# Eviction of the first layer's output projection moved from DVE to ACT, with x added by an accumulating DMA of GpSimd

## The chip, the cores and the metric

The kernel runs on the 8 cores of one Trainium2 chip, one batch element of 2048 tokens per core, with no traffic between the cores. The metric is the device time of the slowest core in microseconds (us). Three runs of the kernel before gave 2263.27, 2264.97 and 2380.41 us, median 2264.97 us. Engines are called PE (TensorE matmul), PEld (its weight loads), DVE (VectorE), ACT (ScalarE), POOL (GpSimd) and SP (SyncE, which only issues DMAs here).

## What is computed

Two layers, each with three mixers side by side, between one input and one output projection:

```python
for i in range(DEPTH):                       # DEPTH = 2
    hdn = _rmsnorm(x, norm_w[i])             # x: (8, 2048, 1024) float32
    u = jnp.einsum('bld,de->ble', hdn, w_in[i])
    y_ssd, y_diff, y_na = ...                # SSD scan, differential attention, neighbourhood attention
    y = jnp.concatenate([y_ssd, y_diff, y_na], axis=-1)     # 2048 wide
    x = x + jnp.einsum('ble,ed->bld', y, w_out[i])
```

The change lies in the last line of the first layer, and in the RMSNorm of the second layer that reads its result.

## The kernel before

Each layer is a sequence of stages with a barrier of all engines between them: projections for the differential attention, that attention, projections for the neighbourhood attention, that attention, the convolution and states of the SSD mixer, and last the output stage (`mo_pe`, `mo_act`, `mo_dve`, `mo_pool`, `mo_sp`). Only the output stage is touched in substance.

The output stage walks in units. Unit u works on chunk u // 2 (128 tokens) and head group u % 2, 32 units in all (`NU`). Every engine runs a loop over u with its own hand-written order; semaphores are all that ties the loops together. In unit u:

- PE: a product with the entering state into bank 6 (L1900, called yo1 here); eight of the sixteen matmuls of an output half into bank 4 (L1882); the intra-chunk product Y (L1908, L1913); the second state product (L1917, yo2); in the first layer, for every second unit, eight transposes of a normalised tile (L1928); the other eight output matmuls (L1882); four small matmuls A for unit u + 2 (L1863); four transposes of the finished SSD output of unit u - 2 into bank 7 (L1945).
- DVE: L1974 (output half plus x), L1983, L1986, two copies L1991, L1998, two products L2006, and in the first layer, for every second unit, L2013, which scales a whole finished tile for the next norm.
- ACT: L2096 (the four transposes out of bank 7 into `S.yst`), L2076, two exponentials L2082, L2109, for every second unit L2113 (transposed normalised tile into `hdnT`), L2121, and for every second unit L2127 (sum of squares of a finished tile).
- POOL: L2023, sometimes a weight load L494, L2048 and L2051 (the norm's root), L2055, L2060, L2064, L2067.
- SP: the loads of a chunk, the load of x for the addition (L1844) and the store of a finished tile (L1848).

An output tile of 128 tokens is 1024 wide and is made in two halves n = 0 and 1, `out_half(u)`, from unit 5 on. There is one bank (bank 4) for it, so the first matmul of a half waits for the eviction of the half before (`o_add`):

```python
    if ks[0] == 0:
        if T + n >= 1:
            e.wait_ge(c.o_add, 2 * T + n)
```

The eviction (L1974) adds bank 4 and the loaded x tile into `O.ot`. `hdn_tile(u)` says which finished tile is normalised in unit u. The first ACT instruction of a unit waits for the PE transposes that close the unit before:

```python
        if 0 <= p < NU:
            e.wait_ge(c.m_tr, l * NU + p + 1)
```

After unit 31 the loops run on for the last output tiles; then the second layer's first projections begin (L528), whose weights in quarters 2 and 3 are loaded by POOL (L494) at the end of the stage.

Of the kernel before, what the change touches and what calls it, by code (L numbers as in the profile page):

```python
# [10 lines left out]
AF = mybir.ActivationFunctionType  # L11
# [320 lines left out]
def signals(c, stack):  # L332
# [31 lines left out]
    c.p_par, c.p_mm, c.p_dve, c.p_act, c.p_cs, c.p_wt = [sem("p_" + n) for n in ("par", "mm", "dve", "act", "cs", "wt")]  # L364
    c.c_halo, c.c_dg, c.c_use, c.c_pre, c.c_out, c.c_ev = [sem("c_" + n) for n in ("halo", "dg", "use", "pre", "out", "ev")]
    c.c_bias = sem("c_bias")
# [17 lines left out]
    c.o_y = [sem("o_y%d" % i) for i in range(2)]  # L384
    c.o_x = [sem("o_x%d" % i) for i in range(2)]
    c.o_st = [sem("o_st%d" % i) for i in range(2)]
    c.o_mm, c.o_add, c.o_sq, c.o_rs, c.o_hb, c.o_tr, c.o_T = [sem("o_" + n) for n in ("mm", "add", "sq", "rs", "hb", "tr", "T")]
# [427 lines left out]
def attn_V(c, e, l, i):  # L815
    D = c.D
    I0, B0 = l * NA_IT, l * NBLK
    h, kt, blk = i // 64, i % 16, i // 16
    e.wait_ge(c.a_P, I0 + i + 1)
    if i == 0:  # L820
        e.wait_ge(c.q_v, (2 * l + 1) * NT)
        e.wait_ge(c.q_g, (2 * l + 1) * NT)
        e.wait_ge(c.q_one, 4 * l + 1)
# [157 lines left out]
def na_S(c, e, l, n):  # L981
# [5 lines left out]
    if hh >= 1 and i == 0:  # L987
        e.wait_ge(c.q_one, 4 * (l + 1))
        e.wait_ge(c.n_q, 16 * (7 * l + hh))
# [456 lines left out]
def cv_pool(c, e, l):  # L1446
    S = c.S
    for b in range(2):
        e.memset(S.pre[b][:, 0:2], 0.0).then_inc(c.c_halo, 1)
        e.memset(S.pre[b][:, L + 2:L + 4], 0.0).then_inc(c.c_halo, 1)  # L1450
    for n in range(4, 7):
# [56 lines left out]
def cv_conv(c, e, l, n, i, T):  # L1508
# [3 lines left out]
    if i == 0:  # L1512
        if n == 0:
            e.wait_ge(c.c_halo, 4 * (l + 1))
        e.wait_ge(c.c_pre, 4 * (l * NCH + n + 1))
        e.wait_ge(c.c_dg, l * NCH + n + 1)
# [293 lines left out]
def mo_sp(c, e, l, xsrc, xdst):  # L1810
# [3 lines left out]
    for ci in range(NT + 5):  # L1814
# [21 lines left out]
        if 0 <= t < NT:  # L1836
            if t % 2 == 0:
                if t >= 4:
                    e.wait_ge(c.o_mm, 2 * (l * NT + t - 2))
                e.dma_start(out=O.yt[t // 2 % 2], in_=c.yT[l][1024:2048, t * 128:(t + 2) * 128].rearrange("(k p) t -> p k t", p=128)  # L1840
                            ).then_inc(c.o_y[t // 2 % 2], 16)
            if t >= 2:
                e.wait_ge(c.o_add, 2 * (l * NT + t - 1))
            e.dma_start(out=O.xt[t % 2], in_=xsrc[t * 128:(t + 1) * 128, :]).then_inc(c.o_x[t % 2], 16)  # L1844
        t = ci - 5
        if t >= 0:
            e.wait_ge(c.o_add, 2 * (l * NT + t + 1))
            e.dma_start(out=xdst[t * 128:(t + 1) * 128, :], in_=O.ot[t % 2]).then_inc(c.o_st[t % 2], 16)  # L1848
    for i in range(2):
        e.wait_ge(c.o_st[i], 16 * (l + 1) * 8)  # L1850


# [96 lines left out]
def hdn_tile(u):  # L1949

    m = u - LAG - 3
    return m // 2 if m >= 0 and m % 2 == 0 and m // 2 < NT else None


def mo_dve(c, e, l):
# [4 lines left out]
    for u in range(-1, NU + 9):  # L1960
        ci, g = u // 2, u % 2
        U = l * NU + u
        w = u + 1
        if out_half(u - 1):
            tt, n = out_half(u - 1)
            T = l * NT + tt
            if n == 0:
                e.wait_ge(c.o_x[tt % 2], 16 * (8 * l + tt // 2 + 1))
                if tt >= 2:
                    e.wait_ge(c.o_st[tt % 2], 16 * (8 * l + tt // 2))  # L1970
                    if fuse:
                        e.wait_ge(c.o_sq, tt - 1)
            e.wait_ge(c.o_mm, 2 * T + n + 1)
# [35 lines left out]
        if fuse and tt is not None:  # L2009
            e.wait_ge(c.o_rs, tt + 1)  # L2010
            if tt >= 2:
                e.wait_ge(c.o_tr, tt - 1)
            e.scalar_tensor_tensor(out=O.hb[tt % 2], in0=O.ot[tt % 2], scalar=O.ss[:, tt:tt + 1], in1=O.nwb,  # L2013
                                   op0=ALU.mult, op1=ALU.mult).then_inc(c.o_hb, 1)
# [12 lines left out]
def mo_pool(c, e, l):  # L2027
    S, O = c.S, c.O
    fuse = l + 1 < NL
    for u in range(-1, NU + 9):  # L2030
# [4 lines left out]
        if w < NU:  # L2035
            mo_t3(c, e, l, w)
        if fuse and u in (4, 8):
            load_qkvg(c, e, l + 1, C_DIFF, [(u - 4) // 4], True)
# [46 lines left out]
def mo_act(c, e, l):  # L2085
# [3 lines left out]
    for u in range(-1, NU + 10):  # L2089
        w = u + 1  # L2090
        p = u - 3
        if 0 <= p < NU:
            e.wait_ge(c.m_tr, l * NU + p + 1)
            if p >= 6:
                e.wait_ge(c.o_mm, 2 * (l * NT + (p - 6) // 2 + 1))
            e.activation(out=S.yst[p % 6], in_=c.bank(7).bitcast(BF16)[:, 0:512].rearrange("p (j t) -> p j t", t=128),  # L2096
                         func=AF.Copy).then_inc(c.m_ys, 1)
        if u + 2 < NU:
            mo_Xb(c, e, l, u + 2)
# [23 lines left out]
        if fuse and tt is not None:  # L2123
            e.wait_ge(c.o_add, 2 * (l * NT + tt + 1))
            if tt >= 1:
                e.wait_ge(c.o_sq, tt)
            e.activation(out=O.sqj, in_=O.ot[tt % 2], func=AF.Square, accum_out=O.ss[:, tt:tt + 1]).then_inc(c.o_sq, 1)  # L2127

# [84 lines left out]
def program_pool(c, e):  # L2213
# [3 lines left out]
    for l in range(NL):  # L2217
# [15 lines left out]
        for i in range(2):  # L2233
            if i == 1:
                e.wait_ge(c.q_one, 4 * l + 3)
            e.memset(c.Qz[i][(1 - i) * 64:(2 - i) * 64, :], 0.0).then_inc(c.q_one, 1)
# [110 lines left out]
```

## Time and profile before

| | |
|---|---|
| median of 3 runs | 2264.97 us |
| profiled execution, its own time | 2266.32 us |
| its span, slowest core (6) | 2264.7 us |
| spans of the other cores | 2241.3 to 2258.0 us |
| PE busy | 1986.5 us, 88% |
| DVE busy | 1366.9 us, 60% |
| ACT busy | 1499.0 us, 66% |
| POOL busy | 925.6 us, 41% |
| mean granted TensorE clock of that core | 0.949 |

The shares are means over all stages. The output stage of the first layer lies between about 943 and 1170 us of the span, that of the second between about 2045 us and the end. A busy matmul row is modelled to the end of its pipeline, so rows of PE overlap each other; starts are what is compared below.

### The profile page before, as it was taken

Reading aid. Unit: us, or ns where it says so; the run is one execution under the profiler, and the core shown is the slowest. Engines: PE = TensorE matmul, PEld = TensorE weight load, DVE = VectorE, ACT = ScalarE, POOL = GpSimd, SP = SyncE. Lnnn points to the kernel's source line nnn. Section 1 sums busy time; section 2 is a strip of 40 time slices with the busy share of each in tenths; the row PEclk is TensorE's granted clock in tenths of the full one; section 3 lists DMA queues with packets and bytes.
Section 4 is the critical chain, followed back from the end, with each engine's and each line's share of the span. In section 5 each row is a group of like instructions: output and inputs, shape, how many; then the busy total and the mean of one; then the engine's idle time right before and its main releaser. Section 6 shows DMA issues by size and latency. Waiting matters only on the chain.

```text
span 2264.7 us, 51029 instructions; the slowest of 8 cores (2241.3 to 2264.7 us)
## 1 busy us (share of the span) xinstructions
PE 1986.5 (88%) x16372; PEld 1102.9 (49%) x16372; DVE 1366.9 (60%) x2090; ACT 1499.0 (66%) x2266; POOL 925.6 (41%) x915
## 2 busy tenths in 40 slices
PE   2998999889988998588979999998998889885998
PEld 0455666545555465244434456664545555542443
DVE  2674445446699165688836644543567972666885
ACT  1568999746688466566733499995657865664663
POOL 2783011145412155278836710112452223444774
PEclk8999999989899999689999999998999999996999
DMA  9115000000754665497650050001008437745884
GB/s 185 50 37 78 11 11 9 33 8 6 138 165 132 128 158 153 156 258 231 208 116 1 1 80 12 11 9 36 1 8 189 160 112 132 174 125 175 256 262 149
DMA packets 199590, 235.74 MB, mean 104 GB/s; under 512 B 43036, under 2 KB 152604, under 8 KB 197288
## 3 DMA queue, kind: packets, MB, share of 16 engines
q1 hardware_dynamic: 148808, 199.84, 28.4%
q0 software_dynamic: 50528, 32.64, 11.4%
q8 instruction: 144, 2.36, 0.4%
q14 instruction: 110, 0.90, 0.1%
HBM read 185.65 MB, written 75.76 MB: 115 GB/s over the span
## 4 chain that ended last, share of the span: by engine, by line
PE 64%; issue 9%; DVE 8%; ACT 8%; DMA 6%; POOL 2%; POOLq 1%; ACTq 0%; DVEq 0%; SPq 0%; another core or an unknown queue 0%
PE psall L528 17%; PE psall L828 11%; PE psall L1504 6%; PE psall L811 6%; PE psall L1882 5%; DMA arena<-w_in 4%; PE psall L1530 3%; PE psall L1022 3%; ACT arena L869 2%; DVE arena L2006 2%; ACT arena L1112 2%; PE psall L996 2%; PE psall L1549 2%; PE psall L1523 2%; ACT psall L2082 1%
## 5 line engine op out<-in xcount | busy, mean ns | idle before, releaser
L528 PE MATMUL psall<-arena 128*128 128x512 bf16 x2048 | 474.0, 391 | 58.1 <-DMA arena<-w_in 36.1
L869 ACT ACTIVATE arena<-psall 128x1024 bf16<-128x1024 f32 x512 | 476.8, 1049 | 16.4 <-PE psall L811 15.2
L528 PEld LDWEIGHTS psall<-arena 128*128 128x128 bf16 x2048 | 201.1, 100 | 303.5 <-issue 89.0
L828 PE MATMUL psall<-arena 128*128 128x129 bf16 x4096 | 333.6, 223 | 10.0 <-DVE arena L900 5.5
L828 PEld LDWEIGHTS psall<-arena 128*128 128x128 bf16 x4096 | 236.4, 98 | 136.7 <-issue 132.2
L1882 PE MATMUL psall<-arena 128*128 128x512 bf16 x1024 | 243.9, 383 | 25.8 <-DVE arena L1974 23.0
L1140 DVE TENSOR_TENSOR arena<-arena 128x640 bf16<-128x640 f32 (+1 forms) x256 | 200.2, 817 | 32.0 <-ACT arena L1112 25.4
L811 PE MATMUL psall<-arena 64*128 64x512 bf16 x1024 | 201.5, 386 | 12.9 <-ACT arena L869 9.7
L1468 POOL TENSOR_TENSOR arena<-arena 128x512 bf16<-128x512 f32 x128 | 132.2, 1063 | 170.7 <-ACT arena L1621 131.7
L879 POOL TENSOR_SCALAR arena<-arena 128x4 f32<-128x4 f32 x32 | 15.4, 481 | 449.7 <-DVE arena L918 449.7
L727 POOL TENSOR_TENSOR arena<-arena 128x16 f32<-128x16 f32 x64 | 191.6, 2994 | 9.8 <-POOL arena L724 0.6
L1504 PE MATMUL psall<-arena 128*128 128x512 bf16 x768 | 180.2, 384 | 5.1 <-SPq L392 5.1
L1112 ACT ACTIVATE arena<-psall 128x640 f32<-128x640 f32 (+1 forms) x256 | 167.1, 682 | 22.8 <-PE psall L994 11.5
L601 ACT ACTIVATE arena<-psall 128x1024 f32<-128x1024 f32 x64 | 65.2, 1023 | 153.9 <-PE psall L528 123.8
L1882 PEld LDWEIGHTS psall<-arena 128*128 128x128 bf16 x1024 | 96.9, 98 | 139.1 <-issue 41.3
L1022 PE MATMUL psall<-arena 128*128 128x512 bf16 x512 | 156.6, 390 | 6.1 <-DMA arena<-w_in 5.0
L1163 POOL TENSOR_TENSOR arena<-arena 128x256 bf16<-128x256 f32 x64 | 56.8, 888 | 237.0 <-DVE arena L1153 237.0
L701 DVE TENSOR_REDUCE arena<-arena 128x16 f32<-128x1024 f32 x64 | 77.9, 1219 | 122.0 <-ACT arena L601 121.5
L900 DVE COPY arena<-psall 128x387 f32<-128x387 f32 (+1 forms) x96 | 43.6, 509 | 166.9 <-PE psall L828 166.9
L1698 DVE TENSOR_TENSOR psall<-psall,arena 128x256 f32<-128x256 f32 x224 | 86.2, 427 | 90.9 <-ACT arena L1639 89.2
L996 PE MATMUL psall<-arena 128*128 128x128 bf16 x1064 | 95.9, 219 | 37.5 <-ACT arena L1112 35.7
L672 DVE TENSOR_TENSOR arena<-psall,arena 128x1024 f32<-128x1024 f32 x64 | 78.1, 1220 | 81.0 <-POOL arena L727 81.0
(197 smaller groups left out, 3571.7 us busy)
## 6 DMA issues: line engine op xcount, KB each, us to landing
arena<-x SPq DMA_DIRECT2D x48, 512.0 KB, 5.9
arena<-na_tab SPq DMA_DIRECT2D x16, 1344.0 KB, 7.7
arena<-w_in POOLq DMA_DIRECT2D x20, 1024.0 KB, 20.7
sz_d<-arena SPq DMA_DIRECT2D x64, 256.0 KB, 2.3
xs_d<-arena SPq DMA_DIRECT2D x64, 256.0 KB, 3.4
arena<-xs_d SPq DMA_DIRECT2D x32, 512.0 KB, 4.4
arena<-s_d SPq DMA_DIRECT2D x64, 256.0 KB, 4.9
arena<-sz_d SPq DMA_DIRECT2D x32, 512.0 KB, 5.8
```

What stands on the lines that cost most here:

```text
L528: t = e.matmul(out, c.hdnT[:, k, tt * 128:(tt + 1) * 128], w, start=(k == 0), stop=(k == 7))
L727: e.tensor_tensor(out=ss, in0=ss, in1=bc(c.mhalf, [128, 16]), op=ALU.pow).then_inc(c.q_rs, 1)
L811: t = e.matmul(bank, D.qkT[pr, 4 + h, kt * 128:(kt + 1) * 128], D.qkT[pr, h, qb * 512:(qb + 1) * 512])
L828: t = e.matmul(c.bank(4 + bk)[:, off:off + 129], D.Pt[i % 3][:, a * 128:(a + 1) * 128], D.V[:, kt, h, :], start=(kt == 0 and off == 0), st ...
L869: e.activation(out=D.Pt[i % 3], in_=c.psall[:, (i % 2) * 1024:(i % 2 + 1) * 1024], func=AF.Exp).then_inc(c.a_P, 1)
L996: t = e.matmul(c.psall[:, o:o + 128], N.qkT[:, 4 + hh // 2, kcol], c.Qz[hh % 2][:, qcol])
L1022: t = e.matmul(z_bank(c, m), c.hdnT[:, k, tt * 128:(tt + 1) * 128], c.Wz[g][:, k, :], start=(k == 0), stop=(k == 7))
L1112: e.activation(out=N.Tb[n % 3][:, 0:nb * 128], in_=c.psall[:, (n % 2) * 1024:(n % 2) * 1024 + nb * 128], func=AF.Exp).then_inc(c.n_T, 1)
L1140: e.tensor_tensor(out=N.Pb[n % 3][:, 0:nb * 128], in0=N.Tb[n % 3][:, 0:nb * 128], in1=N.tab[hh % 2][:, base * 128:(base + nb) * 128], op=A ...
L1468: e.tensor_tensor(out=S.Xd[d][j][:, :, (x % 2) * 128:(x % 2) * 128 + 128].rearrange("p t (h c) -> p t h c", c=64), in0=S.xst[x % 3][:, 4 * ...
L1504: t = e.matmul(c.bank(tb % 2), cv_w(c, n)[:, k, :], c.hdnT[:, k, tb * 512:(tb + 1) * 512], start=(k == 0), stop=(k == 7))
L1882: t = e.matmul(c.bank(4), lhs, c.Wo[:, k, n * 512:(n + 1) * 512], start=(k == 0), stop=(k == 15))
```

## The change

In the first layer only (`fuse`):

- DVE no longer evicts bank 4. ACT copies each half out of it, as the second instruction of its unit, behind L2096. The copy adds nothing.
- x is no longer loaded into a tile of its own. Once both halves of a tile are in SBUF, POOL issues one DMA of 512 KB that adds x (read from HBM) into the tile. It does so in every second unit, right behind L2023, and waits for its last such DMA first.
- The store and the sum of squares wait for that DMA (`o_acc`) in place of the eviction.
- `hdn_tile` moves by one unit, so that sum of squares, root, scaling and transposes of a tile come one unit later on all engines.
- The finished tiles rotate over three buffers (`res_tile`), the third being the former x tile.
- The semaphore `c_halo` is merged into `q_one`, with the counts changed to match.

```diff
 def mo_sp(...)
+            if l + 1 == NL:
+                if t >= 2:
+                    e.wait_ge(c.o_add, 2 * (l * NT + t - 1))
+                e.dma_start(out=O.xt[t % 2], in_=xsrc[...]).then_inc(c.o_x[t % 2], 16)
         t = ci - 5
         if t >= 0:
+            if l + 1 == NL:
+                e.wait_ge(c.o_add, 2 * (l * NT + t + 1))
+            else:
+                e.wait_ge(c.o_acc, 16 * (t + 1))
+                if t >= 2:
+                    e.wait_ge(c.o_st[t % 2], 16 * (t // 2))
+            e.dma_start(out=xdst[...], in_=res_tile(c, l, t)).then_inc(c.o_st[t % 2], 16)
+def res_tile(c, l, t):
+    O = c.O
+    return O.ot[t % 2] if l + 1 == NL else (O.ot[0], O.ot[1], O.xt[0])[t % 3]
 def hdn_tile(u):
-    m = u - LAG - 3
+    m = u - LAG - 4
 def mo_dve(...)
-        if out_half(u - 1):
+        if out_half(u - 1) and not fuse:
 def mo_pool(...)
         if w < NU:
             mo_t3(c, e, l, w)
+        m = out_half(u - 1)
+        if fuse and m and m[1] == 1:
+            tt = m[0]
+            e.wait_ge(c.o_add, 2 * (l * NT + tt + 1))
+            if tt >= 1:
+                e.wait_ge(c.o_acc, 16 * tt)
+            e.dma_start(out=res_tile(c, l, tt), in_=c.x_in[tt * 128:(tt + 1) * 128, :],
+                        accum_op=ALU.add).then_inc(c.o_acc, 16)
 def mo_act(...)          # behind the activation L2096
+        if fuse and out_half(u - 1):
+            tt, n = out_half(u - 1)
+            T = l * NT + tt
+            if n == 0 and tt >= 3:
+                e.wait_ge(c.o_st[(tt - 3) % 2], 16 * ((tt - 3) // 2 + 1))
+                e.wait_ge(c.o_hb, tt - 2)
+            e.wait_ge(c.o_mm, 2 * T + n + 1)
+            e.activation(out=res_tile(c, l, tt)[:, n * 512:(n + 1) * 512], in_=c.bank(4), func=AF.Copy).then_inc(c.o_add, 1)
...
-            e.wait_ge(c.o_add, 2 * (l * NT + tt + 1))
+            e.wait_ge(c.o_acc, 16 * (tt + 1))
             if tt >= 1:
                 e.wait_ge(c.o_sq, tt)
-            e.activation(out=O.sqj, in_=O.ot[tt % 2], func=AF.Square, ...)
+            e.activation(out=O.sqj, in_=res_tile(c, l, tt), func=AF.Square, ...)
```

## Rows read from the trace of the kernel before

**Rows 1.** Windows, first and second output stage: PE, PEld, DVE, ACT, POOL, clock, DMA

```profile
1000.00:1030.00 30.00, 27.33 (x191) 12.86 (x190) 26.54 (x42) 22.36 (x43) 24.64 (x31) 1.00 0.90 258
2125.00:2155.00 30.00, 29.02 (x188) 12.94 (x187) 26.94 (x44) 18.10 (x37) 22.94 (x28) 1.00 0.80 254
```

**Rows 2.** Waits from 965 to 1130 us: waiter, releaser, us in total, times, longest

```profile
ACT arena L2096 <- PE psall L1945: 21.9, 16, 3.4
...
PE psall L1882 <- DVE arena L1974: 13.7, 11, 1.8
```

**Rows 3.** Timeline of two units, 1052 to 1060 us: start, us, instructions [idle before]

```profile
1052.27 0.38 PE L1900 MATMUL psall<-arena 128*128 128x512 bf16 x1
1052.52 1.89 PE L1882 MATMUL psall<-arena 128*128 128x512 bf16 x8
1052.59 0.60 ACT L2096 ACTIVATE arena<-psall 128x512 bf16<-128x512 bf16 x1
1053.08 0.62 ACT L2076 ACTIVATE arena<-arena 128x512 bf16<-128x512 f32 x1
1054.69 0.38 PE L1917 MATMUL psall<-arena 128*128 128x512 bf16 x1
1055.24 0.69 DVE L1998 TENSOR_TENSOR arena<-psall,arena 128x512 f32<-128x512 f32 x1 [0.48 <-PE psall L1917]
...
1057.05 1.38 DVE L2013 SCALAR_TENSOR_TENSOR arena<-arena 128x1024 bf16<-128x1024 f32 x1
1057.83 0.38 PE L1900 MATMUL psall<-arena 128*128 128x512 bf16 x1
...
1058.35 0.68 DVE L1974 TENSOR_TENSOR arena<-psall,arena 128x512 f32<-128x512 f32 x1
1059.39 1.89 PE L1882 MATMUL psall<-arena 128*128 128x512 bf16 x8 [1.18 <-DVE arena L1974]
```

**Rows 4.** Timeline of ACT, 1049 to 1056 us

```profile
1049.94 1.02 ACT L2113 ACTIVATE arena<-psall 128x1024 bf16<-128x1024 bf16 x1
1051.47 1.05 ACT L2127 ACTIVATE arena<-arena 128x1024 bf16<-128x1024 f32 x1
...
1054.26 1.18 ACT L2082 ACTIVATE psall<-psall 128x512 f32<-128x512 f32 x2 [0.56 <-DVE psall L1991]
```

**Rows 5.** Timeline, 1144 to 1146 us: a release of PE by ACT

```profile
1144.64 0.60 ACT L2096 ACTIVATE arena<-psall 128x512 bf16<-128x512 bf16 x1 [0.74 <-PE psall L1945]
...
1145.42 1.89 PE L1882 MATMUL psall<-arena 128*128 128x512 bf16 x8 [0.93 <-ACT arena L2096]
```

**Rows 6.** Timeline of DVE: L1998 in unit 5 and in unit 31

```profile
974.93 0.69 DVE L1998 TENSOR_TENSOR arena<-psall,arena 128x512 f32<-128x512 f32 x1 [2.42 <-PE psall L1917]
...
1137.71 0.69 DVE L1998 TENSOR_TENSOR arena<-psall,arena 128x512 f32<-128x512 f32 x1 [1.89 <-PE psall L1917]
```

**Rows 7.** DMA issues in three windows (1000:1120, 740:750, 985:995): KB, us to landing

```profile
arena<-x SPq DMA_DIRECT2D x9, 512.0 KB, 5.9
...
arena<-rind POOLq DMA_DIRECT2D x2, 256.0 KB, 9.9
...
arena<-w_in POOLq DMA_DIRECT2D x1, 1024.0 KB, 20.1
```

**Rows 8.** Timeline of the stage's end, 1150 to 1185 us

```profile
1150.43 3.61 PE L1882 MATMUL psall<-arena 128*128 128x512 bf16 x16 [0.72 <-DVE arena L1974]
...
1160.21 3.61 PE L1882 MATMUL psall<-arena 128*128 128x512 bf16 x16 [0.94 <-DVE arena L1974]
...
1161.59 0.96 POOL L494 DMA_DIRECT2D arena<-w_in  x1 [0.84 <-issue]
1163.93 0.69 DVE L1974 TENSOR_TENSOR arena<-psall,arena 128x512 f32<-128x512 f32 x1 [1.73 <-PE psall L1882]
1164.39 0.88 POOL L494 DMA_DIRECT2D arena<-w_in  x1 [1.84 <-PE psall L1882]
...
1183.84 3.57 PE L528 MATMUL psall<-arena 128*128 128x512 bf16 x8 [5.47 <-DMA arena<-w_in]
```

More of the change, by code:

```diff
@@ L364, in signals @@
     c.p_par, c.p_mm, c.p_dve, c.p_act, c.p_cs, c.p_wt = [sem("p_" + n) for n in ("par", "mm", "dve", "act", "cs", "wt")]
-    c.c_halo, c.c_dg, c.c_use, c.c_pre, c.c_out, c.c_ev = [sem("c_" + n) for n in ("halo", "dg", "use", "pre", "out", "ev")]
+    c.c_dg, c.c_use, c.c_pre, c.c_out, c.c_ev = [sem("c_" + n) for n in ("dg", "use", "pre", "out", "ev")]
     c.c_bias = sem("c_bias")
@@ L385, in signals @@
     c.o_x = [sem("o_x%d" % i) for i in range(2)]
+    c.o_acc = sem("o_acc")
     c.o_st = [sem("o_st%d" % i) for i in range(2)]
@@ L822, in attn_V @@
         e.wait_ge(c.q_g, (2 * l + 1) * NT)
-        e.wait_ge(c.q_one, 4 * l + 1)
+        e.wait_ge(c.q_one, 8 * l + 1)
     for a in range(8):
@@ L987, in na_S @@
     if hh >= 1 and i == 0:
-        e.wait_ge(c.q_one, 4 * (l + 1))
+        e.wait_ge(c.q_one, 8 * l + 4)
         e.wait_ge(c.n_q, 16 * (7 * l + hh))
@@ L1448, in cv_pool @@
     for b in range(2):
-        e.memset(S.pre[b][:, 0:2], 0.0).then_inc(c.c_halo, 1)
-        e.memset(S.pre[b][:, L + 2:L + 4], 0.0).then_inc(c.c_halo, 1)
+        e.memset(S.pre[b][:, 0:2], 0.0).then_inc(c.q_one, 1)
+        e.memset(S.pre[b][:, L + 2:L + 4], 0.0).then_inc(c.q_one, 1)
     for n in range(4, 7):
@@ L1513, in cv_conv @@
         if n == 0:
-            e.wait_ge(c.c_halo, 4 * (l + 1))
+            e.wait_ge(c.q_one, 8 * (l + 1))
         e.wait_ge(c.c_pre, 4 * (l * NCH + n + 1))
@@ L1967, in mo_dve @@
             if n == 0:
[L1968 removed]
+                e.wait_ge(c.o_x[tt % 2], 16 * (tt // 2 + 1))
                 if tt >= 2:
                     e.wait_ge(c.o_st[tt % 2], 16 * (8 * l + tt // 2))
[L1971 to L1972 removed]
             e.wait_ge(c.o_mm, 2 * T + n + 1)
@@ L2012, in mo_dve @@
                 e.wait_ge(c.o_tr, tt - 1)
-            e.scalar_tensor_tensor(out=O.hb[tt % 2], in0=O.ot[tt % 2], scalar=O.ss[:, tt:tt + 1], in1=O.nwb,
+            e.scalar_tensor_tensor(out=O.hb[tt % 2], in0=res_tile(c, l, tt), scalar=O.ss[:, tt:tt + 1], in1=O.nwb,
                                    op0=ALU.mult, op1=ALU.mult).then_inc(c.o_hb, 1)
@@ L2036, in mo_pool @@
             mo_t3(c, e, l, w)
+        m = out_half(u - 1)
[4 more added lines that the diff above has]
+                e.wait_ge(c.o_acc, 16 * tt)
+            e.dma_start(out=res_tile(c, l, tt), in_=c.x_in[tt * 128:(tt + 1) * 128, :], accum_op=ALU.add).then_inc(c.o_acc, 16)
         if fuse and u in (4, 8):
@@ L2123, in mo_act @@
         if fuse and tt is not None:
-            e.wait_ge(c.o_add, 2 * (l * NT + tt + 1))
+            e.wait_ge(c.o_acc, 16 * (tt + 1))
             if tt >= 1:
                 e.wait_ge(c.o_sq, tt)
-            e.activation(out=O.sqj, in_=O.ot[tt % 2], func=AF.Square, accum_out=O.ss[:, tt:tt + 1]).then_inc(c.o_sq, 1)
+            e.activation(out=O.sqj, in_=res_tile(c, l, tt), func=AF.Square, accum_out=O.ss[:, tt:tt + 1]).then_inc(c.o_sq, 1)
 def load_out(c, e, l, quarters):
@@ L2234, in program_pool @@
             if i == 1:
-                e.wait_ge(c.q_one, 4 * l + 3)
+                e.wait_ge(c.q_one, 8 * l + 3)
             e.memset(c.Qz[i][(1 - i) * 64:(2 - i) * 64, :], 0.0).then_inc(c.q_one, 1)
```

7 lines of the change are left out of this document (2 added, 5 removed).

## The prediction

> **What bounds the kernel now.** I read the busy shares by window first, then the waits of the first layer's output stage, then its timeline. In that stage DVE is the fullest compute engine: 26.5 of 30 us, against 22.4 on ACT [rows 1]. That alone does not make it the bound. PE's granted clock is 1.00 in both windows, and PE is busy 27.3 us of 30 where the second layer's stage shows 29.0 [rows 1]. So the stage has two near bounds that take turns, and the question is which chain closes a unit.
>
> The timeline shows the rhythm. I measure each unit from its yo1 (L1900) to the next. The unit that starts at 1052.27 ends at 1057.83, which is 5.56 us. It splits into three legs: 0.25 us from yo1 to the first output matmul (L1882), 2.17 us from there to yo2 (L1917), and 3.14 us from yo2 to the next yo1. In the last leg DVE works through L1998 and both L2006 before PE may start its second pair of A matmuls [rows 3]. The next unit has the same legs except the first, where L1882 starts 1.56 us after yo1, because DVE did L2013 (1.38 us) ahead of L1974 and bank 4 came free late [rows 3]. That is 6.87 us, so a pair of units takes 12.43 us, and the stall on L1974, 13.7 us in 11 waits, is its visible part [rows 2]. From unit 5 to unit 31 the 26 units took 162.8 us, 6.26 us each or 12.5 a pair [rows 6].
>
> One more wait matters for the change. ACT's first instruction of each unit, L2096, stood idle 21.9 us in 16 waits for the transposes with which PE closes the unit before [rows 2]. It starts 0.32 us after yo1, although it is first in line [rows 3]. In the kernel before nothing on PE hangs on it at once.
>
> **The change, part by part.**
>
> *DVE loses L1974.* That frees 2 x 0.60 us of DVE per pair, and L2013 no longer stands before an eviction. The first leg of the second unit would so be free of its 1.31 us excess (1.56 less 0.25).
>
> *ACT gets the eviction, behind L2096.* This is the main term. The order is now: PE's closing transposes, L2096, eviction, then PE's first output matmul of the next unit. With one bank for output halves, this is a closed loop through every unit. Counted from yo1: L2096 starts at 0.32; the next ACT instruction follows 0.49 later (L2076 behind L2096), at 0.81 [rows 3]. The trace has no f32 copy of 128x512 from PSUM to SBUF on ACT in this stage. The nearest row is L2082, two of the same size in 1.18 us, so 0.59 each [rows 4]; L2096 with 0.60 and L2113 with 1.02 for twice the elements [rows 4] bound it between 0.5 and 0.6, and I take 0.59. The end is at 1.40. PE's start after a release lies 0.18 us behind the end of an ACT instruction [rows 5] and 0.36 behind that of L1974 when more semaphores follow (1058.35 + 0.68 to 1059.39) [rows 3]; I take 0.25. So the first leg becomes 1.65 us in every unit, where it was 0.25 and 1.56. The other legs stay: 2.17 is PE's own work, and 3.14 starts from yo2, which now comes later, so a free DVE cannot start it sooner. A unit is 6.96 us, a pair 13.92.
>
> *The norm, one unit later.* DVE's L2013 now runs in the gap that the eviction leaves, at no cost: it ends about 1.4 us after the second L2006, and L1983 and L1986 are only due for yo2, nearly 4 us into the unit. PE's eight transposes stay behind yo2, beside DVE's L1998 and L2006, as before. On ACT the same unit holds L2113 and L2127. From the start of L2113 to the next L2096 took 2.65 us (1049.94 to 1052.59) with ACT never idle [rows 3, 4]. L2113 cannot start before the transposes are through, some 0.5 us behind L1998, which is 4.37 + 0.5 = 4.87 from yo1; L2096 is then ready at 7.5, where the loop asks for it at 6.96 + 0.32 = 7.28. That is 0.25 us more per pair: 14.2 us.
>
> *The accumulating DMA.* Its issue costs POOL an unknown time; the nearest row is L494, 0.96 us [rows 8]. POOL's next product that ACT waits for (L2055, for L2121) bears about 2.7 us of issue before L2096 is late, so I book nothing. Below nothing is excluded, since an issue only adds to POOL. What it costs if that cover is gone is one for one above 2.7 us per pair. The landing is the larger unknown. Issued 1.5 us into the odd unit, behind the eviction, it must be in SBUF before L2127, which may start 13.9 + 0.3 - 1.3 = about 13 us after the first yo1 plus the 0.25 just booked. So some 12 us from issue to landing are hidden, and each microsecond beyond is lost once per pair. Nearest rows: the load of the same 512 KB of x by SP in this stage, 5.9 us; two loads by POOL of 128 rows of 4 KB each, 9.9 us; and POOL's 1 MB of w_in, 20.1 us [rows 7]. I take 9 us, nearest to POOL's rows of the same shape, with 5.9 and 20.1 as ends. The first DMA that feels the queue is the second tile's: it is issued about 7 us behind L494's 1 MB in the same queue, and lands no earlier than 20.1 - 7 + 3 = 16 us. That is 4 us over the cover, once.
>
> As to the rate, the Trainium skill's page "DMA: Bandwidth & Descriptors", section "Anatomy of one DMA — SWDGE (gpsimd) path", puts such a transfer at 2.0 us plus bytes over 436e3, an estimate of 3.2 us for 512 KB, which would leave the sum as it is. Its page "Collectives: The Full Stack", section "The bandwidth ceiling: the fold count and why AG ≠ RS ≠ AR", says that an adding DMA reads two sources over one ring and runs at half the rate, and speaks against the change. The rows of POOL's queue here are slower than the first of these figures.
>
> *SP.* The x load leaves its queue. The store now waits for the accumulation, about a unit longer, with the next chunk's loads queued behind it. Those are fetched well over two units ahead of use (SP's own wait before them is on A products of two chunks back), so this costs nothing; without that slack it would cost up to one landing.
>
> *The end of the stage.* Four to five output halves remain after unit 31. There ACT's L2127 can hold the next eviction until the accumulation has landed; with 9 us against a pair of about 9.8 (two halves from 1150.43 to 1160.21 [rows 8]) I book 1.5 us. Then the second layer. Before, POOL issued w_in quarter 2 at 1161.59, quarter 3 at 1164.39, and PE's L528 had to wait for the latter until 1183.84 [rows 8]. That is 22.2 us from the first issue, in one queue. Now POOL first waits for the last eviction (L1974 ended at 1164.6 [rows 8]) and puts the last accumulation ahead of both loads. So the queue starts 3.9 us later with some 4 us more in it: +8 us (5 to 11). The later norm of the last tile hides behind these loads. The last store and the barrier move by as much and end together with them.
>
> *The rest* (semaphore merged, three buffers) has one answer: nothing.
>
> **Sum**, against the profiled execution's own 2266.32 us. 26 units at 6.96 are 181.0, plus 11 x 0.25 = 2.8, less 162.8: +21.0. Queue behind w_in +4. Tail halves +1.5. Late weights +8. Together +34.5, so 2300.8 for that execution, which lies 1.35 us above the median of 2264.97: 2299 us as a median.
>
> **The rivals.**
>
> *DVE was the bound (faster).* If an eviction on ACT were ready in time, the pair would be two plain units, 2 x 5.56 = 11.1 us against 12.5: 13 x 1.4 = 18 us won, less the 8 at the end: 2255 us. For it speaks DVE's 26.5 of 30 [rows 1], against it that L2096 already starts after yo1 [rows 3] and that the eviction stands behind it. It decides where the eviction ends less than 0.25 us after yo1. The Trainium skill's page "Perfetto Trace Analysis", section "Optimizing Scalar/DVE Operations", would have it so: offload to Scalar where DVE is saturated. 8%.
>
> *Landing is the bound (much slower).* If the accumulation takes 14 us, 2 us per pair over 14 pairs are +28: 2327 us; at w_in's 20.1 it would be 8 x 14 = +113. L2127 would wait, and L2096 with it. For it speaks the DMA share of 0.90 in the stage [rows 1], against it the 5.9 us of the x load [rows 7]. It decides above 12 us. 17%.
>
> *Half of it comes back.* The eviction waits as computed but the end terms and the second tile vanish, or the last leg shrinks by 0.5 us with a free DVE: 2270 to 2286 us. 20%.
>
> *The change does not do what it says*, that is, x is still loaded separately or DVE still evicts: excluded by the diff.
>
> **How the numbers follow.** The forecast has 55%, with 2286 to 2312 as its own range (release 0.18 to 0.36, end terms 5 to 11, queue 0 to 6). The range of 8 in 10 leaves out the lower part of the faster rival and landings above some 14 us: 2272 to 2330. A measurement of this kernel tells about 2% from no change. Slower by over 2% means above 2310: the landing rival and the top of the forecast, 0.24. Faster by over 2% means below 2220, beyond even the faster rival: 0.01. Within: 0.75.
>
> **What would show it.** In the profile after: the eviction on ACT right behind L2096 and PE's L1882 waiting for it in nearly every unit, 1.1 to 1.6 us each, in place of 11 waits on L1974; units of 7.0 us from yo1 to yo1; L2096 still waiting for L1945; DVE busy below 24 us of 30; accumulations landing in 6 to 12 us, the second tile's later; PE's wait for w_in at the layer's start longer by 8 us than [rows 8]; the second layer's output stage unchanged. I am wrong if units are 5.6 us long (ACT hides it), or if L2127 waits for the DMA in every pair.

## The result and the profile after

The kernel after takes 2294.54 us, the median of four runs (2293.35 to 2297.18). The kernel before, run beside it, has a median of 2263.27 us (2260.99 to 2264.97). That is 31.3 us more; the ratio is 1.0144, with a 95% interval from 1.013 to 1.0158, or 1.4% slower. Executions in which the cores of one die ran longer at a lower clock than the other die are left out of every comparison here. The profiled execution of after took 2297.18 us, with a span of 2295.6 us on its slowest core (1).

The two output stages in windows, the first layer's and then the second's, with the columns of [rows 1]:

```profile
1000.00:1030.00 30.00, 24.11 (x166) 11.05 (x165) 22.10 (x33) 21.04 (x41) 24.10 (x28) 1.00 0.81 231
2150.00:2180.00 30.00, 29.03 (x186) 12.79 (x185) 26.87 (x45) 18.52 (x38) 22.48 (x28) 1.00 0.89 270
```

Against [rows 1], DVE fell from 26.54 to 22.10 us of 30 in the first stage, and PE fell with it, from 27.33 to 24.11. The relieved engine and the engine that should profit are both less busy in the same time, so each unit has become longer. The second stage, whose code is the same, shows PE busy 29.0 us as before.

The waits of the first stage, 965 to 1130 us, which answer to [rows 2]: waiter, releaser, us in total, times, longest.

```profile
DVE arena L2008 <- PE psall L1929: 42.5, 22, 3.2
PE psall L1894 <- ACT arena L2122: 28.4, 22, 1.7
ACT arena L2113 <- PE psall L1957: 24.1, 14, 3.4
```

L1894 is the output matmul (L1882 before), L2122 the eviction on ACT, L2113 what was L2096. PE now waits for the eviction in nearly every unit, 28.4 us in 22 waits, where it waited 13.7 us in 11 for L1974. L2113 still waits for the transposes with which PE closes a unit (L1957). These two lines are the two halves of a loop. The top line shows that DVE waits for PE.

One unit from yo1 (L1912) to yo1, to set beside [rows 3]:

```profile
1008.19 0.38 PE L1912 MATMUL psall<-arena 128*128 128x512 bf16 x1
1008.50 0.60 ACT L2113 ACTIVATE arena<-psall 128x512 bf16<-128x512 bf16 x1
1009.00 0.59 ACT L2122 ACTIVATE arena<-psall 128x512 f32<-128x512 f32 x1
...
1009.94 1.89 PE L1894 MATMUL psall<-arena 128*128 128x512 bf16 x8 [1.38 <-ACT arena L2122]
...
1012.12 0.38 PE L1929 MATMUL psall<-arena 128*128 128x512 bf16 x1
...
1015.26 0.38 PE L1912 MATMUL psall<-arena 128*128 128x512 bf16 x1
```

The legs, from yo1 to the first L1894, from there to yo2 (L1929) and from yo2 to the next yo1, are 1.75, 2.18 and 3.14 us, 7.07 in all. The last two are those of [rows 3] to within 0.01 us. Only the first is new: L2113 starts 0.31 us after yo1, the eviction behind it ends at 1009.59, and PE goes on 0.35 us later.

Set over the whole stage, medians of the eight cores (us), taken from the starts of yo1, of the last eviction and of the first matmul of the next layer's attention (L811 before, L812 after):

| | first to last yo1 (units 0 to 31) | to the last eviction | to the next attention | sum |
|---|---|---|---|---|
| before | 189.8 | 33.2 | 131.5 | 355.3 |
| after | 214.9 | 34.0 | 140.9 | 389.9 |
| difference | +25.1 | +0.9 | +9.4 | +34.6 |

Each line comes from one execution. Two later versions whose units have the same code as after's show 212.0 and 212.3 us in the first column, and two later versions whose end is that of before, or nearly so, show 132.5 and 134.0 in the third; differences of 2 to 3 us in this table are therefore not to be read as effects.

So the loss lies in two places, the units and the end of the stage. The end, to be read with [rows 8], on core 1:

```profile
1188.30 0.59 ACT L2122 ACTIVATE arena<-psall 128x512 f32<-128x512 f32 x1
...
1189.49 0.90 POOL L2053 DMA_DIRECT2D arena<-x  x1 [7.91 <-ACT arena L2122]
1196.35 1.84 POOL L495 DMA_DIRECT2D arena<-w_in  x2 [5.95 <-issue]
1198.26 0.19 POOL L2065 TENSOR_SCALAR arena<-arena 128x1 f32<-128x1 f32 x1
...
1199.32 1.28 DVE L2023 SCALAR_TENSOR_TENSOR arena<-arena 128x1024 bf16<-128x1024 f32 x1 [16.29 <-POOL arena L2068]
...
1200.97 1.01 PE L1940 MATMUL psall<-arena 128*128 128x128 bf16 x8 [13.00 <-DVE arena L2023]
...
1201.78 7.28 PE L529 MATMUL psall<-arena 128*128 128x512 bf16 x24
...
1211.59 1.89 PE L529 MATMUL psall<-arena 128*128 128x512 bf16 x8 [0.36 <-PEq L393]
```

Between the last accumulation and the weight loads POOL has nothing to do but its arrival at the barrier (`arrive`, a drain), and it stands there for 5.95 us, against 0.84 in [rows 8]. The root of tile 14 (L2065, L2068) is queued behind that, DVE's L2023 behind the root, and PE behind L2023, for 13.00 us. PE passes the barrier at 1211.59, 22.7 us after the last eviction ended.

The drain ends when the accumulation has landed. It landed 5.5 us after the start of its issue, at 1194.94, by this row (1188:1197):

```profile
arena<-x POOLq DMA_DIRECT2D x1, 512.0 KB, 5.5
```

POOL goes on at 1196.35, 1.41 us later, and on each of the eight cores the distance is 1.41 us, though the accumulations took from 5.2 to 6.1 us to land. Behind the gap PE also runs slower for a while: the 24 matmuls of L529 take 7.28 us, and the same 24 in the kernel before (core 6) take

```profile
1164.11 5.34 PE L528 MATMUL psall<-arena 128*128 128x512 bf16 x24
```

The issues on the queues, in three windows as in [rows 7] (985:1000, 995:997, 1000:1120): KB, us from issue to landing.

```profile
arena<-w_in POOLq DMA_DIRECT2D x1, 1024.0 KB, 15.5
```

```profile
arena<-x POOLq DMA_DIRECT2D x1, 512.0 KB, 11.0
```

```profile
arena<-x POOLq DMA_DIRECT2D x8, 512.0 KB, 5.9
```

The second tile's accumulation, behind a weight load of 1 MB, took 11.0 us; over the whole stage the least is 5.2 and the median 5.6 us on this core, and the medians of the others are 5.5 to 6.9 us. On no core does an L2152 (the sum of squares, L2127 before) wait for a DMA.

### The profile page after: what moved, and what is told of

Its sections match the earlier page's. It is cut to its first block, busy times and chain, and to the rows that moved or that the text cites. A ratio compares the mean times of both kernels' runs of the same rounds, so it can differ in the third digit from the quotient of the medians.

```text
span 2295.6 us, 51041 instructions; the slowest of 8 cores (2279.0 to 2295.6 us)
## 1 busy us (share of the span) xinstructions
PE 1994.3 (87%) x16372; PEld 1107.2 (48%) x16372; DVE 1345.4 (59%) x2058; ACT 1517.4 (66%) x2298; POOL 940.0 (41%) x931
## 4 chain that ended last, share of the span: by engine, by line
PE 63%; issue 10%; ACT 10%; DVE 8%; DMA 6%; POOL 2%; ACTq 1%; POOLq 0%; DVEq 0%; SPq 0%; PEldq 0%; another core or an unknown queue 0%; PEld 0%
PE psall L529 16%; PE psall L829 11%; PE psall L1505 6%; PE psall L812 6%; PE psall L1894 5%; PE psall L1531 3%; ACT arena L870 3%; PE psall L1023 3%; DMA arena<-w_in 3%; DVE arena L2016 2%; ACT arena L1113 2%; PE psall L997 2%; PE psall L1550 2%; PE psall L1524 2%; PE psall L593 1%
## 5 line engine op out<-in xcount | busy, mean ns | idle before, releaser
L529 PE MATMUL psall<-arena 128*128 128x512 bf16 x2048 | 469.3, 388 | 48.6 <-DMA arena<-w_in 27.4
L870 ACT ACTIVATE arena<-psall 128x1024 bf16<-128x1024 f32 x512 | 477.0, 1052 | 16.8 <-PE psall L812 15.8
L529 PEld LDWEIGHTS psall<-arena 128*128 128x128 bf16 x2048 | 200.4, 100 | 290.1 <-issue 73.2
L1894 PE MATMUL psall<-arena 128*128 128x512 bf16 x1024 | 248.0, 387 | 46.5 <-ACT arena L2122 41.1
L812 PE MATMUL psall<-arena 64*128 64x512 bf16 x1024 | 202.2, 387 | 12.7 <-ACT arena L870 9.4
L1894 PEld LDWEIGHTS psall<-arena 128*128 128x128 bf16 x1024 | 97.6, 99 | 163.8 <-issue 67.9
L1640 ACT ACTIVATE arena<-psall 128x256 bf16<-128x256 f32 x240 | 81.7, 383 | 65.8 <-PE psall L1550 64.9
```

The lines of the kernel that those rows point to most:

```text
L529: t = e.matmul(out, c.hdnT[:, k, tt * 128:(tt + 1) * 128], w, start=(k == 0), stop=(k == 7))
L812: t = e.matmul(bank, D.qkT[pr, 4 + h, kt * 128:(kt + 1) * 128], D.qkT[pr, h, qb * 512:(qb + 1) * 512])
L870: e.activation(out=D.Pt[i % 3], in_=c.psall[:, (i % 2) * 1024:(i % 2 + 1) * 1024], func=AF.Exp).then_inc(c.a_P, 1)
L1894: t = e.matmul(c.bank(4), lhs, c.Wo[:, k, n * 512:(n + 1) * 512], start=(k == 0), stop=(k == 15))
```

## The experiments

The theory under test has two parts. That a closed loop through PE's transposes, ACT and the eviction sets the units is the prediction's. That the end of the stage is a queue of late work behind POOL's drain comes from the profile after. The rivals are that the landing of the accumulation costs the time, that the later norm costs it, and that ACT's load does, wherever the eviction stands in ACT's order. "After" and "before" name the kernel that a version starts from. All ratios are to the kernel before.

### The eviction first on ACT

```diff
 def mo_act(...)
         p = u - 3
+        (eviction of bank 4 by ACT)
         if 0 <= p < NU:          # L2113, the transposes into S.yst
             e.wait_ge(c.m_tr, l * NU + p + 1)
...
-        (eviction of bank 4 by ACT)
```

> The changed kernel with ACT's eviction ahead of the copy of the transposes (L2113) in each unit, nothing else. My theory (PE's closing transposes, then L2113, then the eviction, then PE again is a closed loop): the eviction can now start while PE does the A products and the transposes. In the unit behind one without the norm's transposes the first leg falls from 1.65 to about 0.25 us; behind one with them ACT is busy until 0.3 us after yo1, and the leg is about 1.1. A pair falls from 14.05 to some 12.1 us, 12 to 13 times: 2294.5 - 24 = 2270 us (2266 to 2276). Rival (the place in ACT's order does not matter, the accumulating DMA or ACT's load is the cost): 2290 to 2296.

Measured: 2286.8 us, ratio 1.0096 (1.0077 to 1.0114). The units fell from 214.9 to 203.3 us; the whole is 17 us above the expected value and below the rival's range, so neither held in full. Every other unit is now short, 5.65 us at the median, but the one between takes 7.37. On core 1 (L2115 is here the eviction):

```profile
1053.04 1.05 ACT L2152 ACTIVATE arena<-arena 128x1024 bf16<-128x1024 f32 x1
...
1054.08 0.59 ACT L2115 ACTIVATE arena<-psall 128x512 f32<-128x512 f32 x1
...
1055.03 3.55 PE L1894 MATMUL psall<-arena 128*128 128x512 bf16 x8 [1.71 <-ACT arena L2115]
...
1061.07 0.60 ACT L2115 ACTIVATE arena<-psall 128x512 f32<-128x512 f32 x1 [1.83 <-PE psall L1894]
...
1062.44 0.38 PE L1912 MATMUL psall<-arena 128*128 128x512 bf16 x1
...
1062.65 1.89 PE L1894 MATMUL psall<-arena 128*128 128x512 bf16 x8
```

At 1061.07 the eviction ends before yo1 and L1894 follows 0.21 us behind yo1 with no wait. At 1054.08 it comes straight behind L2152: the two 1024-wide activations of the norm (L2138 and L2152), with L2146 between them, now close the unit that precedes it, and the loop goes through them. The same stretch shows the eight matmuls in 3.55 us instead of 1.89. Another cost shows at the second tile, whose accumulation now really is waited for:

```profile
997.67 1.06 ACT L2152 ACTIVATE arena<-arena 128x1024 bf16<-128x1024 f32 x1 [1.59 <-DMA arena<-x]
```

It took 12.8 us to land behind the 1 MB of weights. On seven of the eight cores that wait is there, 0.5 to 4.1 us long.

### The eviction on DVE, without the addition

```diff
 def mo_act(...)
-        (eviction of bank 4 by ACT)
 def mo_dve(...)                  # in the place of L1974
+            e.tensor_copy(out=res_tile(c, l, tt)[:, n * 512:(n + 1) * 512], in_=c.bank(4))
```

> The changed kernel with the eviction as a plain copy on DVE, where the addition stood before; the accumulating DMA, the later norm and the three buffers stay. My theory: the units go back to 5.6 and 6.9 us and the half-clock stretches mostly vanish, while the end of the stage stays long: 2294.5 - 24 = 2270 us (2267 to 2276). Rival (DMA, later norm or their waits cost the time): above 2288 us.

Measured: 2283 us, ratio 1.0083 (1.0061 to 1.0104). From the first to the last yo1 it takes 200.3 us, 14.6 less than after, with the accumulation by DMA left in. So the place of the eviction, and not the DMA, makes up most of the units' loss. The whole is 13 us slower than expected: against before, 10.5 us remain in the units and 10.3 at the end (141.8 us), with 3.0 won in the tail between them.

### The norm one unit later, alone, on the kernel before

```diff
 def hdn_tile(u):
-    m = u - LAG - 3
+    m = u - LAG - 4
 def mo_dve(...)
-                        e.wait_ge(c.o_sq, tt - 1)
+                        e.wait_ge(c.o_hb, tt - 1)
```

> The kernel before with the norm of a finished tile one unit later and nothing else (for the two tile buffers DVE also waits for its own last scaling before it overwrites a tile). The addition stays on DVE and x is loaded by SP. This prices the shift alone. The run with the eviction on DVE kept 7 us more per ten pairs than the kernel before (5.77 and 7.45 us a unit against 5.56 and 6.98). If the shift is the cause: units as there, and 2264 + 9 = 2273 us. If the cause is POOL's accumulating DMA or its waits, units stay at 5.6 and 7.0 and the time within 2263 to 2269 (the wait on its own costs 0.2 us a pair).

Measured: 2268.1 us, ratio 1.0015 (0.9969 to 1.0061). The time lies in the range given for the accumulating DMA as the cause, but the units are as long as the other case had them. The end is 132.5 us against 131.5, so a later norm alone does not lengthen it by more than one execution differs from another. The units, however, take 198.1 us against 189.8. The sum is 360.9 against 355.3, and the interval of the whole time takes in both that and nothing.

This gives a ladder from before to after, one part at a time. In the units: the norm later +8.3 (189.8 to 198.1), the addition by DMA +2.2 (to 200.3, the version before this one), the eviction on ACT +14.6 (to 214.9). At the end: +1.0 (to 132.5), +9.3 (to 141.8), -0.9 (to 140.9). Only the steps well above 3 us are more than one execution can differ from another. The steps are in this order only; once the loop sets the units, the later norm has its place under it.

### The accumulation cut to 8 KB

```diff
-            e.dma_start(out=res_tile(c, l, tt), in_=c.x_in[rows, :], accum_op=ALU.add)
+            e.dma_start(out=res_tile(c, l, tt)[:, 0:16], in_=c.x_in[rows, 0:16], accum_op=ALU.add)
```

x is added only in 16 of 1024 columns; the rest of the first layer's residual is left out.

> The changed kernel with the accumulating DMA cut to 16 of 1024 columns, so that x is added only there; issue, waits and order stay. If the transfer itself (landing, HBM, queue) is off the path inside the stage, the units stay at 7.0 us, and only the end shrinks, where POOL's arrival waits for it to land: 2294.5 - 3 = 2291 us (2288 to 2294). If its traffic costs something in every pair, or brings the half-clock stretches, the stage shortens and the time is below 2285.

Measured: 2291 us, ratio 1.011 (1.0076 to 1.0143). The time is as expected, but not its place. The accumulations land in 2.2 to 5.9 us, and still a stage has 212.3 us of units against 214.9. Of those 2.6 us, 1.8 are fewer stretches at the lower clock (sized as told below), and the versions of the next section have 212.0 and 212.3 with the full accumulation. This rules the landing out as the cause of the units' loss. At the end it does show on POOL:

```profile
1182.87 0.90 POOL L2053 DMA_DIRECT2D arena<-x  x1 [7.91 <-ACT arena L2122]
1186.56 1.84 POOL L495 DMA_DIRECT2D arena<-w_in  x2 [2.79 <-issue]
```

POOL's stand ahead of the weight loads falls from 5.95 to 2.79 us, with the size of the DMA it has in flight as the only difference, and again it ends 1.40 us after the landing on every core. PE's 13.00 us before L1940 fall by as much, to 9.8. But the end as a whole is 140.6 us against 140.9: of the 2.9 us by which the barrier comes sooner (median of the cores) nothing is left at the next attention. On core 1 a part of it, 1.8 us, stands behind the barrier as a longer wait of PE for DVE (L673).

### The end of the stage in another order

Two orders on POOL, both laid over after. In the last odd unit of the first, the root comes first, then the arrival at the barrier, weight quarter 2, the accumulation, quarter 3; in all its other units, too, the root goes ahead of the accumulation. In the second, only the last odd unit is changed, and the accumulation stands ahead of both loads:

```diff
 def mo_pool(...)                 # last odd unit
-    (accumulation) (arrive) (w_in quarter 2) (w_in quarter 3) (root of tile 14)
+    (root of tile 14) (arrive) (w_in quarter 2) (accumulation) (w_in quarter 3)     # first
+    (root of tile 14) (arrive) (accumulation) (w_in quarter 2) (w_in quarter 3)     # second
```

> The changed kernel with another order on POOL: the norm's root (L2065, L2068) ahead of the accumulating DMA, and at the last such unit first the root, then POOL's arrival at the barrier, the load of weight quarter 2, the accumulation, and quarter 3. Theory: at the end POOL's arrival waits some 6 us for its own accumulation to land, with the two loads and the root of tile 14 behind it, and PE stood 13.0 us idle on L2023. Units stay at 7.03 us; PE's 13 us shrink to under 5 and the loads start 6 us sooner: 2294.5 - 7 = 2287 us (2284 to 2291). Rival (the second layer waits for its weights as long anyway): 2293 to 2296.

> The changed kernel with POOL's order changed in one unit, the last odd one: root of tile 14, POOL's arrival at the barrier, the accumulation, then the loads of weight quarters 2 and 3. In the run with quarter 2 ahead of the accumulation, PE's gap of 13 us shrank to 3.3, but the last accumulation then took 11.8 us to land behind quarter 2, and ACT waited 11.2 us for it. If those two are the whole of the long end, both go: from the last eviction to the next attention 141 us becomes 133, and 2294.5 - 8 = 2286 us (2283 to 2289). Rival (the last tile's norm, one landing long, keeps the end as it is): 2291 to 2295.

Measured: 2292.25 us, ratio 1.0127 (1.011 to 1.0144), and 2294.5 us, 1.0132 (1.0117 to 1.0147). The end takes 141.7 and 139.8 us. The first order, on core 3:

```profile
1190.42 0.82 PE L1940 MATMUL psall<-arena 128*128 128x128 bf16 x8 [3.31 <-DVE arena L2023]
...
1203.60 1.06 ACT L2154 ACTIVATE arena<-arena 128x1024 bf16<-128x1024 f32 x1 [11.23 <-DMA arena<-x]
...
1207.63 1.01 PE L1940 MATMUL psall<-arena 128*128 128x128 bf16 x8 [9.74 <-DVE arena L2023]
```

PE's gap of 13.00 us is down to 3.31, which shows that POOL's order made it. The gap then comes back at the next tile, as 9.74 us, because the last accumulation is queued behind a weight load. The second order avoids that, on core 1:

```profile
1191.16 0.61 PE L1940 MATMUL psall<-arena 128*128 128x128 bf16 x8 [3.30 <-DVE arena L2023]
...
1198.53 1.06 ACT L2160 ACTIVATE arena<-arena 128x1024 bf16<-128x1024 f32 x1 [5.65 <-DMA arena<-x]
...
1207.14 1.89 PE L529 MATMUL psall<-arena 128*128 128x512 bf16 x8 [0.57 <-SPq L393]
1214.67 1.89 PE L529 MATMUL psall<-arena 128*128 128x512 bf16 x8 [2.92 <-DMA arena<-w_in]
```

PE's second gap is 3.9 us here. Now SP is the last at the barrier, having waited for the store of the last tile (8.3 us, behind an accumulation of 6.9), and behind that the weights are late by 2.92 us. Both orders miss their expected gain; the second lands in its rival's range. After the last eviction three chains run beside each other: root to norm, accumulation to store to barrier, and the weights. In these two versions and in the one with 8 KB, taking time from one left the end within 1.1 us of after's, with another wait in its place.

### The best order of both

```diff
 def mo_act(...)
+        (eviction ahead of L2113, as in the first experiment)
 def mo_pool(...)
+    (the first of the two orders of the end)
```

> Both edits, eviction ahead of L2113 and POOL's order at the end. If they are separate terms, their gains add: 2294.5 - 24 - 7 = 2263 us (2257 to 2270), level with the kernel before. Rival (with shorter units the end is bound by the weight loads alone): 2268 to 2272.

Measured: 2280.7 us, ratio 1.0077 (1.0059 to 1.0095), outside both ranges. The stage's sum is 12.9 us under after's, where the two parts alone gave 10.5 and 0.3; the end stays at 142.8.

### The sum of squares one ACT unit later

```diff
 def mo_act(...)                  # with the eviction first
-        (sum of squares L2152, end of the unit before)
+        (sum of squares, behind the copy of the transposes)
```

> The changed kernel with the eviction ahead of L2113 (as in the run that gave 2286.8 us) and ACT's sum of squares moved behind it into the next unit. There the pair was 12.94 us, 5.65 and 7.29, and the long unit waited for L2138, L2146, L2152 and only then the eviction. If that ACT chain sets the long unit, it falls by up to the 1.2 us of L2152 and its accumulator read: 6.2 us, a pair of 11.9, 12 times: 2286.8 - 12 = 2275 us (2270 to 2280). Rival (ACT's total load is what counts, or the landing of the accumulation that L2152 waits for): 2283 to 2288.

Measured: about 2272.9 us, ratio 1.0035 (1.0024 to 1.0047), as expected. Units 0 to 31 now take 193.5 us, within 4 us of before, a pair 12.62. ACT has the same instructions as in after, only in another order, and 21.4 of the 25.1 us that the units lost are gone: so it is the order and not ACT's load that costs them. The eviction no longer stands behind two wide activations. With this and the second order of the end:

> Eviction ahead of L2113, sum of squares one ACT unit later (that kernel gave 2273.4 us), and POOL's order at the end as in the run beside it. If the end is a term of its own: 2273.4 - 8 = 2265 us (2261 to 2269), level with the kernel before. Rival: 2271 to 2275.

Measured: about 2270 us, ratio 1.0021 (1.0011 to 1.0032), above the expected range. Some 26 of the change's 31 us are then gone, and the kernel is still no faster than before. The end is still 141.0 us.

### The early weights earlier

```diff
-        if fuse and u in (4, 8):       # w_in quarters 0 and 1, 1 MB each
+        if fuse and u in (1, 4):
```

> The kernel with the eviction ahead of L2113 (2286.8 us), with POOL's two early weight loads in units 1 and 4 in place of 4 and 8. There one unit near the second accumulation took 10.3 to 10.8 us in most cores, with ACT's sum of squares waiting for the accumulation of x. If that is the accumulation standing behind 1 MB of weights in POOL's queue, that unit shrinks to some 7 us and the stage by 3 to 4: 2283 us (2281 to 2285). Rival (it is traffic of all queues, or late loads of SP): 2286 to 2288.

This is laid over the first experiment. Measured: 2282.2 and 2282.8 us in two executions, too few for a ratio; the expected value was 2283. The longest landing falls from 12.8 to 9.3 us and the units take 200.4 us against 203.3. That is the price of 512 KB queued behind 1 MB in one queue, where it shows.

### The scaling behind the eviction, on the kernel before

```diff
 def mo_dve(...)
         (eviction L1974 of unit u)
+        tt = hdn_tile(u - 1)
+        (L2013, scaling of tile tt)
...
-        tt = hdn_tile(u)
-        (L2013, at the end of the unit)
```

> The kernel before with one order changed on DVE: the scaling L2013 of a finished tile comes behind the next unit's addition L1974 instead of ahead of it. If the first leg of every second unit (1.56 us against 0.25) was that order, the leg falls to 0.25 and up to 1.2 us per pair is saved, less what DVE then owes in L1983 and L1991: 0.4 to 0.9 us in 13 pairs, 2264 - 8 = 2256 us (2252 to 2260). Rival (DVE is full, and what is not late in the first leg is late in the third): 2262 to 2267.

Measured: 2250.7 us, ratio 0.9927 (0.9895 to 0.996), some 5 us better than expected and below the range. This beats both kernels. It asks whether the stall of [rows 3] could be had without moving any work to another engine. On core 3 (L1981 is here the scaling):

```profile
1056.12 0.68 DVE L1974 TENSOR_TENSOR arena<-psall,arena 128x512 f32<-128x512 f32 x1
1056.71 1.46 DVE L1981 SCALAR_TENSOR_TENSOR arena<-arena 128x1024 bf16<-128x1024 f32 x1
...
1056.90 0.38 PE L1900 MATMUL psall<-arena 128*128 128x512 bf16 x1
...
1057.23 1.89 PE L1882 MATMUL psall<-arena 128*128 128x512 bf16 x8
...
1063.21 0.38 PE L1900 MATMUL psall<-arena 128*128 128x512 bf16 x1
```

The eviction is through before yo1, L1882 follows yo1 by 0.33 us instead of 1.56, and the 1.46 us of scaling lie under PE's matmuls. The window tells the same:

```profile
1000.00:1030.00 30.00, 29.10 (x197) 13.72 (x199) 28.59 (x44) 21.36 (x42) 26.39 (x31) 1.00 0.90 268
```

DVE is busier than ever (28.59 us of 30, on core 6) and the kernel is faster. Pairs take 11.80 us, the units 179.4 in all against 189.8.

## Why the prediction was right, and where it was not

**The loop term was right.** It stood on the first leg growing to 1.65 us in every unit and the other two staying. The row gives 1.75, 2.18 and 3.14, and medians over cores are 7.08 and 6.97 us a unit, 14.05 a pair against 14.2 forecast. From the first to the last yo1 the loss is 25.1 us; the terms that lie there were 21.0 and 4. The version with ACT's eviction first and the one with DVE's are the test: the loss shrinks to 13.5 and 10.5 us when the eviction does not stand behind L2113, with everything else in place. What remains in the one is mostly the norm's two wide activations ahead of the eviction: with the sum of squares moved behind it, 3.7 us are left. In the other it is about what the later norm costs alone.

**The 0.25 us for ACT's norm chain did not appear as such.** From L2138 to the next L2113 took 2.65 us as reckoned (core 1, 1005.85 to 1008.50), but L2113 still started 0.31 us behind yo1.

**The queue term was mis-sized.** I booked 4 us for the second tile. The landing took 11.0 us, inside the 12 of cover, so it cost nothing in after. In the version whose units are shorter it took 12.8 and made L2152 wait 1.59 us. The landing in general was taken as 9 us and measured 5.6; within the cover no term of the sum hung on it. The Trainium skill's page "DMA: Bandwidth & Descriptors", section "Anatomy of one DMA — SWDGE (gpsimd) path", gives 2.0 us and bytes over 436e3, an estimate of 3.2 us: the shortest measured, 5.2, is above it. Its page "Collectives: The Full Stack", section "The bandwidth ceiling: the fold count and why AG ≠ RS ≠ AR", has the adding step of a collective, with its two reads on one ring, at half the rate of a plain copy; here the adding DMA lands within 0.3 us of the plain load of the same x by SP in [rows 7], 5.9 us, so that cost is not to be seen at this size.

**Not forecast: PE at the lower clock.** In [rows 1] the granted clock was 1.00, and I let the loop's waits leave it there. After has stretches like this, core 1:

```profile
1043.45 0.38 PE L1912 MATMUL psall<-arena 128*128 128x512 bf16 x1
1045.29 3.54 PE L1894 MATMUL psall<-arena 128*128 128x512 bf16 x8 [1.46 <-ACT arena L2122]
```

```profile
1043.00:1053.00 10.00, 8.34 (x50) 3.54 (x48) 6.11 (x10) 6.35 (x12) 6.16 (x8) 0.83 0.78 226
```

Eight matmuls take 3.54 us where they take 1.89: for that long PE runs at 1.2 GHz, the lower of its two levels, and the window's mean is 0.83. I estimate their cost as follows, from the six cores whose records are complete. For each unit from 5 to 30, the least time that any core needed is taken as undisturbed; the median core then lies 5.6 us above the sum of these in after, 2.1 in before, 3.8 in the version with the small addition and 0.4 in that with the deferred scaling. So 3.5 us of the units' loss are put down to such stretches, and they took the room of the 4 us that the queue did not cost. That the two errors of the sum cancelled was luck. The undisturbed units alone grew from 161.1 to 182.6 us: 21.5, against 21.0 forecast, in which the 2.8 for ACT's norm chain is included.

**The step that failed is at the end.** The prediction said that the later norm of the last tile "hides behind these loads", and that the last store and the barrier "end together with them". It had +8 us from weights that land late. The end did grow by 9.4, but not so. PE waited for w_in, at the layer's start, in the kernel before (core 6, 1165:1315; 0 to 5.0 us on the other cores):

```profile
PE psall L528 <- DMA arena<-w_in: 7.6, 2, 5.5
```

and in after (core 1, 1189:1340) there is no such wait; what stands there is

```profile
PE psall L1940 <- DVE arena L2023: 13.0, 1, 13.0
```

The 13.0 came and the 7.6 went. The loads themselves were late, as forecast: the last of them landed 22.6 us after the start of the last eviction against 16.1 before (medians of the cores). But the barrier had moved from 8.6 to 23.1 us after it, so PE no longer met them. I had put quarter 2 later by 3.9 us; against the last eviction it was issued 10.4 us later (core 1 against core 6).

The mechanism that I had not seen is POOL's arrival at the barrier: with a DMA of its own in flight it stood 5.95 us, 2.79 with the small one, both to 1.4 us past the landing, and 0.84 in the kernel before with none, and what is queued behind it (two weight loads, the root of tile 14) is late by as much. In costing the move I asked how many issues POOL was given and not what its drain waits for.

That POOL's order makes PE's gap of 13.0 us is shown: it fell to 3.3 us in both other orders. That it makes the 9.4 us of the end is not: the end stayed within 1.1 us of after's in them, as the landing of the accumulation, the store behind it or the weights were then waited for. The later norm alone moves the barrier from 8.6 to 13.9 us and the end only to 132.5, so by itself it does hide, as the prediction said; the ladder puts 9.3 us of the end on the step that brings in the DMA. What in that step would have to go for the end to be as short as before, no run shows. So the 8 us of this term came near the 9.4 measured by another path than the one reckoned, which is luck.

**The tail.** The halves after unit 31 cost 0.9 us for 1.5 forecast.

**The rivals.** That DVE was the bound fell at once: DVE is less busy and so is PE. The Trainium skill's page "Perfetto Trace Analysis", section "Optimizing Scalar/DVE Operations", says that moving work to Scalar may make sense where DVE is saturated; here DVE at 26.5 of 30 us was near that, the move cost 1.4%, and the version with DVE at 28.6 of 30 is the fastest. Landing as the bound fell with the 5.6 us and with the small addition. That half comes back did not happen: 31.3 of 34.5 us arrived. The sum of the decomposition, 34.6, is 3.3 above the difference of the whole time; where the other stages gave that back was not followed.

**Open.** The norm one unit later costs the kernel before 8.3 us in its units (5.77 us at the median for the short unit against 5.56, and more stretches at the lower clock), and I had booked nothing for DVE's part of that move, which holds only while the loop covers it. Most of it is such stretches (7.3 us above the undisturbed sum against 2.1; the undisturbed sum itself grew by 2.3); what makes the short unit 0.2 us longer was not tried. Nor do the runs say why one wait of PE is followed by such a stretch and another of the same length is not.

## What to carry to other kernels

Before moving work off a nearly full engine, follow the first instruction that waits for it: if the new place is behind an instruction that itself waits for the waiting engine, a closed loop takes the place of a stall, and the freed engine goes idle with the rest. Try the cheaper cure first: leave the work where it is and let the instruction that somebody waits for go ahead of the one nobody waits for (1.4 us of scaling put behind the eviction gave 0.7%, the move to another engine lost 1.4%). And count a DMA that is put on an engine's queue not only as an issue: everything behind the next drain of that engine waits until it has landed, as it did here on POOL.

## What the runs showed of the hardware

- A drain on POOL's sequence stood 2.79 us with an accumulation of 8 KB and 5.95 us with one of 512 KB issued just before (core 1), and in both POOL went on 1.4 us after the landing on all eight cores. With no DMA just ahead of it, it stood 0.84 us in the kernel before and 2.1 us in the two other orders of the end.
- The issue of an accumulating DMA of 128 rows of 4 KB cost POOL 0.90 us. It landed in 5.2 us at the least, 5.6 at the median, 6.9 just ahead of two 1 MB loads of the same queue and 11.0 to 12.8 behind one (core 1).
- Eight matmuls of 128x512 took 3.54 us at the lower level of the clock and 1.89 at the upper. In the kernel with the deferred scaling, where L1882 waits for L1974 only 1.6 us in all (core 3, 965 to 1130 us), one of six cores had one unit more than 1.2 us above the least of its index; in after cores had up to three, and with the eviction first on ACT three or four.
